# Moving the taps of a depthwise convolution between engines, with finer ring steps and first loads on two queues

## The edit

The taps are split 17 to VectorE, 4 to ScalarE, 10 to GpSimd; TensorE adds all 31. ScalarE copies `conv_in` into two PSUM banks, from which VectorE reads it for all taps but the first. GpSimd's products go to the place of `xs`. `dw_taps` is loaded by ScalarE's queue after sub-layer 3. Fewer filler matmuls stand between the steps of the convolution. In sub-layer 1 the last four steps are multiplied as two pairs, so that ring slots are given back two at a time; the groups of the spatial mixing are laid out to match. The first loads are issued by two queues.

```diff
+U_PAIRS = ((4, 5), (6, 7))
-    PIECES += [("in", q, s, half) for steps, _ in sub[SUPERS] for half in range(2) for s in steps]
+    for steps, _ in sub[SUPERS]:
+        PIECES += [("in", q, s, half) for part in (U_PAIRS if (q, steps[0]) == (1, 4) else (steps,)) for half in range(2) for s in part]
-X_REST_AFTER = 1
+ISSUED_BY_ACT = (1, 3, 5)
+X_REST_BEFORE = 2
-DVE_TAPS, ACT_TAPS, OWN_TAPS = range(0, 14), range(14, 22), range(22, TAPS)
-TAP_SLOTS = 4
+DVE_TAPS, ACT_TAPS, POOL_TAPS = range(0, 17), range(17, 21), range(21, TAPS)
+TAP_SLOTS, POOL_SLOTS = 4, 3
 def sum_order():
+    ready = {j: n + 1 for n, j in enumerate(DVE_TAPS)}
+    ready.update({j: 1 + 1.7 * (n + 1) for n, j in enumerate(POOL_TAPS)})
+    ready.update({j: 1 + 4 * (n + 1) for n, j in enumerate(ACT_TAPS)})
+    return sorted(ready, key=lambda j: (ready[j], j))
...
@@ sync
             load_x(0)
-            load_slab(0)
+            load_slab(sp, 1)
             load_x(1)
-            for j in range(1, SLABS):
-                load_slab(j)
+            load_slab(sp, 3)
             for n in range(1, len(PIECES)):
+                if n in ISSUED_BY_ACT:
+                    continue
...
-                if n == PLACE["in", 5, 0, 0]:
-                    sp.wait_ge(*used.at(("out", 3, N_OUT[3] - 1)))
-                    sp.dma_start(dw_taps[:], params[:, O_DW:]).then_inc(par_loaded, 16)
@@ gpsimd
+                if is_kind(q, "conv"):
+                    pool.wait_ge(taps_loaded, 16)
+                    pool.wait_ge(*turned.at((("in", 4, 0), M[-1])))
+                    for n, j in enumerate(POOL_TAPS):
+                        if n >= POOL_SLOTS:
+                            pool.wait_ge(*tap_added.at(POOL_TAPS[n - POOL_SLOTS]))
+                        pool.tensor_tensor(tap_pool[:, n % POOL_SLOTS], conv_in[:, :, CONV_AT + j:CONV_AT + j + OWN],
+                                           dw[:, :, j:j + 1].broadcast_to([P, KT, OWN]), ALU.mult).then_inc(pool_tap.now(j), 1)
@@ scalar
+            load_slab(act, 0)
+            load_slab(act, 2)
+            for n in ISSUED_BY_ACT:
+                act.dma_start(w_raw[n], weights[weight_row(PIECES[n])]).then_inc(raw_loaded[n], 16)
...
+                if q == 3:
+                    act.wait_ge(*used.at(("out", 3, N_OUT[3] - 1)))
+                    act.dma_start(dw_taps[:], params[:, O_DW:]).then_inc(taps_loaded, 16)
 def scaled_taps():
+                for band in M:
+                    act.wait_ge(*turned.at((("in", 4, 0), band)))
+                    of = conv_in[:, :, tokens(band)].rearrange("p (b k) t -> p b k t", b=2)
+                    act.activation(conv_psum[:, :, :, tokens(band)], of, ACT.Copy).then_inc(conv_copied.now(band), 1)
@@ vector
+                for i, j in enumerate(DVE_TAPS):
+                    of = conv_psum if i else conv_in[:].rearrange("p (b k) t -> p b k t", b=2)
+                    if i == 1:
+                        dve.wait_ge(*conv_copied.at(M[-1]))
+                    if i >= TAP_SLOTS:
+                        dve.wait_ge(*tap_added.at(DVE_TAPS[i - TAP_SLOTS]))
+                    ...
+                    dve.tensor_tensor(halves, of[:, :, :, CONV_AT + j:CONV_AT + j + OWN], weight, ALU.mult).then_inc(dve_tap.now(j), 1)
@@ tensor
+            def u_chunk(part, half):
+                steps = U_PAIRS[part]
+                for band in M:
+                    for j in range(SLABS):
+                        k = SLABS * half + j
+                        for g in range(STRIPS):
+                            piece = ("in", 1, steps[g // 2], half)
+                            at = j * WIDE + (g % 2) * GD
+                            ins = pe.matmul(sums(("in", 1, 2), band)[strip(g), part * GD:(part + 1) * GD], xs[:, k, tokens(band)],
+                                            raw(piece)[:, at:at + GD], start=(k == 0), stop=(k == KT - 1))
+                            if band == M[-1] and j == SLABS - 1 and g % 2:
+                                ins.then_inc(used.now(piece), 1)
...
-                in_chunk(q, 2, 0, nothing, lambda pos: v_moment(pos) if pos < 2 else None)
+                u_chunk(0, 0)
+                u_chunk(0, 1)
+                u_chunk(1, 0)
                 for to in M:
                     mix(to)
-                in_chunk(q, 2, 1, nothing, nothing)
+                u_chunk(1, 1)
@@ convolution
-                keep_awake(7)
+                keep_awake(2)
                 add_taps()
-                keep_awake(3)
+                keep_awake(1)
                 channel_sums(0)
-                keep_awake(5)
+                keep_awake(2)
                 channel_sums(1)
-                keep_awake(9)
+                keep_awake(4)
                 out_chunks(q)
```

More of the change, by code:

```diff
@@ L207, in build_trunk @@
         x_fm = sb("x_fm", [P, KT, SLOTS])
-        xs = sb("xs", [P, KT, SLOTS])
+        xs_at = region(4 * KT * SLOTS)
+        xs = sb("xs", [P, KT, SLOTS], at=xs_at)
         room = region(4 * FT * SLOTS)
@@ L287, in build_trunk @@
         assert cursor[0] <= nc.sbuf_usable_end, (cursor[0], nc.sbuf_usable_end)
-        bank = [ctx.enter_context(nc.psum_tensor(f"bank{i}", [P, WIDE], F32)) for i in range(8)]
+        bank = {i: ctx.enter_context(nc.psum_tensor(f"bank{i}", [P, WIDE], F32)) for i in range(4)}
+        double = ctx.enter_context(nc.psum_tensor("double", [P, 2, WIDE], F32))
+        bank.update({4: double[:, 0], 5: double[:, 1]})
+        bank.update({i: ctx.enter_context(nc.psum_tensor(f"bank{i}", [P, WIDE], F32)) for i in (6, 7)})
+        conv_psum = double[:, :, 0:SLABS * MID].rearrange("p b (k t) -> p b k t", t=MID)
         gains = par[:, O_NORM:O_DW_B].rearrange("p (n k) -> p n k", k=KT)
@@ L300, in strip, with group_of @@
             return slice(BAND * g, BAND * (g + 1))
+        def group_of(g, n):
+            return STRIPS * n + g
         def half_rows(hh):
@@ L377, in build_trunk @@
                             for w in ("eight", "four", "two", "one")])
+        pool_tap = Signal(sem("pool_tap"), POOL_TAPS)
+        conv_copied = Signal(sem("conv_copied"), M)
         xs_first = Signal(sem("xs_first"), range(KT))
@@ L464, in turn_emptied, with load_slab @@
             return turn_copied.at(use)
+        def load_slab(engine, j):
+            at = slice(j * WIDE, (j + 1) * WIDE)
+            engine.dma_start(w_raw[0][:, at], weights[weight_row(PIECES[0])][:, at]).then_inc(slab_loaded[j], 16)
         block = ctx.enter_context(nc.Block())
@@ L499, in _ @@
                         for b in M:
-                            sp.dma_start(s_bias[strip(g), b], sgu_bias[strip(b), 2 * g:2 * g + 2]).then_inc(sgu_loaded, 16)
-                        columns = slice(g * WIDE, (g + 1) * WIDE)
-                        sp.dma_start(sgu_gain[strip(g)], sgu_gain_shift[0, columns].partition_broadcast(BAND)).then_inc(sgu_loaded, 16)
+                            sp.dma_start(s_bias[strip(g), b], sgu_bias[strip(b), g:GROUPS:STRIPS],
+                                         allow_slow_non_contiguous=True).then_inc(sgu_loaded, 16)
+                        for n in range(2):
+                            columns = slice(group_of(g, n) * GD, (group_of(g, n) + 1) * GD)
+                            sp.dma_start(sgu_gain[strip(g), n * GD:(n + 1) * GD],
+                                         sgu_gain_shift[0, columns].partition_broadcast(BAND)).then_inc(sgu_loaded, 16)
                 if n == SHIFT_AFTER:
@@ L505, in _ @@
                     for g in range(STRIPS):
-                        columns = slice(g * WIDE, (g + 1) * WIDE)
-                        sp.dma_start(sgu_shift[strip(g)], sgu_gain_shift[1, columns].partition_broadcast(BAND)).then_inc(shift_loaded, 16)
-                if n == PLACE["in", 5, 0, 0]:
-                    sp.wait_ge(*used.at(("out", 3, N_OUT[3] - 1)))
-                    sp.dma_start(dw_taps[:], params[:, O_DW:]).then_inc(par_loaded, 16)
+                        for n in range(2):
+                            columns = slice(group_of(g, n) * GD, (group_of(g, n) + 1) * GD)
+                            sp.dma_start(sgu_shift[strip(g), n * GD:(n + 1) * GD],
+                                         sgu_gain_shift[1, columns].partition_broadcast(BAND)).then_inc(shift_loaded, 16)
             for band in L:
@@ L612, in copy_turn @@
                 if is_kind(q, "sgu"):
-                    src = turn_bank(use)[:].rearrange("p (k i) -> p k i", i=BAND)
-                    act.activation(g_fm[:, :, tokens(pair)], src, ACT.Copy).then_inc(turn_copied.now(use), 1)
+                    src = turn_bank(use)[:].rearrange("p (n k i) -> p n k i", n=2, i=BAND)
+                    to = g_fm[:, :, tokens(pair)].rearrange("p (n k) i -> p n k i", n=2)
+                    act.activation(to, src, ACT.Copy).then_inc(turn_copied.now(use), 1)
                     return
@@ L901, in convolution @@
             def convolution():
-                dve.wait_ge(par_loaded, 32)
+                dve.wait_ge(par_loaded, 16)
```

(71 more changed lines are left out.)

31 lines of the change are left out of this document (10 added, 21 removed).

## The computation

```python
def swiglu(h, w_gate, w_up, w_down):
    return (jax.nn.silu(h @ w_gate) * (h @ w_up)) @ w_down          # 1024 -> 2 x 2816 -> 1024

def sgu_mixer(h, ...):                                              # layer 0
    u, v = jnp.split(jax.nn.gelu(h @ w_in), 2, axis=-1)             # 1024 -> 2 x 2048
    v = layer_norm(v, ln_g, ln_b)
    mixed = einsum('gts,bcsgd->bctgd', tril(w_spatial), chunks(v)) + bias
    return (u * mixed) @ w_out

def conv_mixer(h, ...):                                             # layer 1
    a, gate = jnp.split(h @ w_pw1, 2, axis=-1)
    y = a * jax.nn.sigmoid(gate)
    y = lax.conv_general_dilated(y, w_dw[:, None, :], window_strides=(1,), padding=[(30, 0)],
                                 feature_group_count=1024) + b_dw   # 31 taps for each channel
    return jax.nn.silu(layer_norm(y, ln_g, ln_b)) @ w_pw2

for i in range(2):
    x = x + 0.5 * rms(swiglu(rms(x), ...));  x = x + rms(mixer_i(rms(x)));  x = x + 0.5 * rms(swiglu(rms(x), ...))
```

## Baseline

| what | value |
|---|---|
| time, median of 3 (lowest) | 607.97 us (607.09) |
| profiled execution: its time, and the span of its slowest core | 607.21 us, 605.4 us |
| TensorE busy, VectorE, ScalarE, GpSimd | 95%, 19%, 15%, 6% of the span |
| HBM read | 178.19 MB; 339 GB/s from 300 to 470 us |
| share of the DMA engines, 180 to 190 us; 240 to 260 us; 260 to 280 us; 300 to 470 us | 0.00; 0.73; 0.95; 1.00 |
| first matmul begins, its third | 6.21 us; 9.99 us, both after waits for weights |
| `conv_in` complete; taps summed | 488.5 us; 515.8 us |
| load of `dw_taps`: issued, landed | 462.1 us, 30.3 us later |
| fillers (`keep_awake`), busy | 1% of the chain that ended last |

### One profiled run, no edit

The page is one execution under the profiler, slowest core; times in us unless marked ns, Lnnn a source line. Parts: engine busy times, 40 slices in busy tenths (PEclk is TensorE's granted clock), DMA queues, the critical chain, the costliest instruction groups (busy, mean ns, idle before and its releaser), DMA issues.

```text
span 605.4 us, 11645 instructions; the slowest of 8 cores (599.0 to 605.4 us)
## 1 busy us (share of the span) xinstructions
PE 576.4 (95%) x5311; PEld 300.4 (50%) x5311; DVE 115.4 (19%) x275; ACT 91.0 (15%) x206; POOL 38.9 (6%) x72
## 2 busy tenths in 40 slices
PE   4999999999999999999999999999998979979995
PEld 1334334353333433345524956365796334835694
DVE  0000000000005112412311103211104158131112
ACT  1211001011000112120100101100101146401010
POOL 1300010000001300001200001200002100020000
PEclk9999999999999999999999999999999979989998
DMA  8999989999644476799999999999999999999991
GB/s 227 340 347 350 294 212 344 338 345 339 238 154 123 155 227 224 216 300 317 342 344 343 345 337 318 333 347 344 345 338 327 332 345 347 340 333 300 334 336 19
DMA packets 29601, 179.21 MB, mean 296 GB/s; under 512 B 6768, under 2 KB 7152, under 8 KB 8176
## 3 DMA queue, kind: packets, MB, share of 16 engines
q1 hardware_dynamic: 29408, 178.41, 88.1%
q10 hardware_dynamic: 144, 0.05, 0.0%
HBM read 178.19 MB, written 0.26 MB: 295 GB/s over the span
## 4 chain that ended last, share of the span: by engine, by line
PE 90%; DMA 6%; DVE 2%; issue 1%; ACT 1%; SPq 0%
PE bank L1139 25%; PE bank L1022 18%; PE bank L1189 17%; PE bank L1041 10%; PE bank L1007 9%; DMA dw_taps<-params 5%; PE bank L1248 4%; PE bank L1125 3%; DMA ring<-weights 1%; PE bank L1370 1%; PE bank L1259 1%; PE bank L1229 0%; PE bank L1057 0%; DVE add_x L823 0%; DVE x_fm L825 0%
## 5 line engine op out<-in xcount | busy, mean ns | idle before, releaser
L1139 PE MATMUL bank<-ring,xs 128*32 128x512 f32 (+3 forms) x1984 | 177.7, 514 | 9.4 <-issue 3.2
L1139 PEld LDWEIGHTS bank<-ring,xs 128*32 128x32 f32 x1984 | 91.8, 110 | 86.5 <-issue 73.4
L1022 PE MATMUL bank<-ring,xs 128*128 128x512 f32 x240 | 111.8, 615 | 7.9 <-DMA ring<-weights 7.9
L1022 PEld LDWEIGHTS bank<-ring,xs 128*128 128x128 f32 x240 | 44.9, 195 | 68.2 <-issue 63.7
L1189 PE MATMUL bank<-ring,h_fm 128*32 128x256 f32 x1408 | 77.7, 379 | 0.0
L1189 PEld LDWEIGHTS bank<-ring,h_fm 128*32 128x32 f32 x1408 | 65.7, 110 | 10.8
L1041 PE MATMUL bank<-ring,h_fm 128*64 128x512 f32 (+1 forms) x176 | 59.8, 602 | 0.0
L1007 PE MATMUL bank<-ring,xs 128*64 128x512 f32 (+1 forms) x256 | 54.8, 571 | 0.0
L1041 PEld LDWEIGHTS bank<-ring,h_fm 128*64 128x64 f32 (+1 forms) x176 | 21.6, 163 | 36.0 <-issue 36.0
L1007 PEld LDWEIGHTS bank<-ring,xs 128*64 128x64 f32 x256 | 17.1, 136 | 35.5 <-issue 34.6
L720 DVE SCALAR_TENSOR_TENSOR h<-bank,pre_inv,gate 128x256 f32<-128x256 f32 (+1 forms) x27 | 12.5, 464 | 115.5 <-ACT gate L606 115.5
(11 more groups left out here) (139 smaller groups left out, 285.0 us busy)
## 6 DMA issues: line engine op xcount, KB each, us to landing
ring<-weights SPq DMA_DIRECT2D x167, 1024.0 KB, 22.3
ring<-weights SPq DMA_DIRECT2D x4, 256.0 KB, 7.9
x_fm<-x_in SPq DMA_DIRECT2D x2, 192.0 KB, 4.3
x_fm<-x_in SPq DMA_DIRECT2D x1, 384.0 KB, 11.5
mix_a<-spatial SPq DMA_DIRECT2D x1, 384.0 KB, 25.4
sgu_gain<-sgu_gain_shift SPq DMA_DIRECT2D x4, 64.0 KB, 3.7
sgu_shift<-sgu_gain_shift SPq DMA_DIRECT2D x4, 64.0 KB, 17.7
out<-x_fm SPq DMA_DIRECT2D x2, 128.0 KB, 2.5
```

Of the source, the lines that this page charges most:

```text
L1022: ins = pe.matmul(sums(phase, unit)[:], xs[:, k, A_TOKENS], raw(piece)[:, j * WIDE:(j + 1) * WIDE], start=(k == 0), stop=(k == KT - 1))
L1139: ins = pe.matmul(to, xs[:, k, tokens(band)], rhs, start=(k == 0 and first == 0), stop=(k == KT - 1 and first + many == len(steps)))
```

## Forecast, written ahead of the run

TensorE, busy nearly throughout, and the DMA engines, without pause from 300 us, bound the end. Room of 6.5 us plus loads earlier by 1.5 (start), about 2 (pairs) and 1.5 (pause) made 11.5 us: 596.5 us, range 591.5 to 602.

## Measured

Run time stayed within half a per cent, up by 0.47%.

| | before | changed |
|---|---|---|
| ratio of the times | 1 | 1.0047, 95% interval 1.0025 to 1.0069 |
| lowest time | 605.73 us | 606.94 us |
| profiled execution: its time, and the span of its slowest core | 607.21 us, 605.4 us | 608.83 us, 607.0 us |

The forecast was 596.5 us. The kernel became slower by half a per cent. (Executions in which some cores ran at a lower granted clock for long are left out of the ratio on both sides; they were 16 of 22 with the changed kernel, so that its plain median, 633.82 us, says little.)

A forecast was written before the change was run, and what follows sets the result against it.

The forecast's parts named there:

- TensorE's 31 additions at 0.43 us take 13.3 us: In the convolution's taps: TensorE adds all 31 products at 0.43 us each, 13.3 us in all.
- the 13 us that the taps were to save: In the convolution: the sum is there some 14 us after conv_in instead of 27.3 us, saving 13 us.
- The loads come forward by 5 us, and TensorE can end 6.5 us sooner even without that: Weight loads: earlier start 1.5, pairs about 2, vanished pause 1.5 us; with loads unchanged the end could still gain 6.5 us.
- room behind the last piece: At the end: last piece lands near 589.3 us, TensorE could end at 591 instead of 597.5 us, 6.5 us gained.
- the pause near 548 us: In the weight loads near 548 us: a pause goes away and brings the loads forward by 1.5 us.
- GpSimd's products take about 1.0 us: In the convolution's taps: GpSimd needs about 1.0 us per product of 512 columns, 10 to 11 us for its ten.
- The feared disturbance of the two engines: Taps: GpSimd and VectorE disturb each other, GpSimd's products over 3 us each, about 611 us total; slower by over 2%: 0.03.
- The table early: In the convolution: loading the taps' table earlier removes VectorE's 3.92 us wait for it.
- Fewer fillers: On TensorE's path: fewer filler matmuls and the two waits of 1.4 us for pieces give another 3 us.
- The first loads save 1 to 2 us: At the kernel's start: the changed first loads shorten TensorE's path by 1 to 2 us.
- The pairs bring the loads forward by about 2 us: Sub-layer 1's last four steps: ring slots given back in pairs bring the weight loads forward by about 2 us.
- The last stage becomes bound by DMA: At the end: TensorE's path shortens by some 17 us, the transfers less, so DMA sets the last stage.

## Afterwards

### Why the prediction was wrong

**The main cause.** The forecast was 11.5 us faster; the kernel is 0.47% slower (interval 0.25% to 0.69%). Two things made it slower instead of faster. Moving nine taps from VectorE's own sum to TensorE made TensorE's additions the limit of the convolution, at 0.86 us each: 31 additions took 26.8 us where 22 and their gaps had taken 20.9, and this ate what the early table had gained. And the new start, with the first loads on two queues, put TensorE 1.6 us behind in the first 190 us, which stayed until the end. With the first loads back on one queue in the old order the kernel took 604.34 to 607.10 us, a ratio of 0.995 (0.9893 to 1.0007) to the kernel before, with the last statistics 2.4 us earlier than in the whole change; with only the early table in the kernel before, the ratio was 0.9945 (0.9918 to 0.9973). A third thing kept 596.5 us out of reach whatever the additions cost: the loads of the weights ended 2 us later than before, not 5 us earlier.

**"TensorE's 31 additions at 0.43 us take 13.3 us": wrong by half, and the step that failed in the convolution.** The rate came from a timeline row of four MATMUL records in 1.88 us, read as four taps. It was two: 22 taps showed as 44 records. Right is 0.86 us for one tap, 26.7 us for all. The same profile held the warning: the 22 additions of before had run from 493.9 to 515.8 us on the slowest core, 22 us, which is near their own cost (22 x 0.86 = 18.9 us) plus a few microseconds at the lower clock. An engine that is already busy for 19 of 22 us can't take 9 more units of the same work and finish earlier. When ten of the 31 additions were left out, with all products still made, the additions ended 9.1 us earlier, 0.87 us for each that remained. Of the 13 us that the taps were to save nothing came: from the last input matmuls to the last addition the changed kernel needs 39.9 us, in the mean of the cores, and the kernel before 38.0.

The Trainium skill, "FP8 and Floating Point Precision", section "TensorE Precision Notes", says that a true FP32 product makes four passes through the array. An estimate from it, with one column a cycle at 2.4 GHz, is 4 x 512 / 2.4 = 853 ns for 512 columns, and the trace agrees with 0.86 us from one tap to the next.

**"The loads come forward by 5 us, and TensorE can end 6.5 us sooner even without that": wrong, and this is the step that carried the number.** The forecast of 11.5 us was this sum: 6.5 us of room behind the last piece, plus 1.5 by the start, 2 by the pairs and 1.5 by a pause that goes away. In the mean of the eight cores the last piece landed at 589.6 us before and at 591.5 us in the changed kernel, 2 us later, and with the first loads back on one queue at 589.5 us again. In all six traces it landed 399.3 to 400.0 us after the transposes of sub-layer 0's output, whatever the convolution did (the kernel before, the changed kernel, and four others that differ from one of these in one thing; in one of the four, two cores with a low clock are left out). So only the start moved the end of the loads. Why the pause near 548 us, which did become shorter on the slowest core (a DMA share of 0.95 instead of 0.73 from 545 to 550 us), brought nothing was not tried.

The room was too large as well. It came from a landing at 589.3 us on the slowest core, read from the mean share of the DMA engines; the piece landed at 591.4 us. In the mean of the cores TensorE ended its last product with weights 4.8 us behind the last landing before the change. With only the early table it was 2.1 us, and with ten additions left out 2.2 us on six cores. From these an estimate of the room is 4.8 - 2.1 = 2.7 us, and the early table alone already used 2.4 of it. In the changed kernel the lag was 3.6 us, so additions at the forecast's price would have brought about 1.5 us more at the end (an estimate, 3.6 - 2.1), not 13.

**"GpSimd's products take about 1.0 us": right.** They took 1.06 us (the first 1.6). VectorE's took 0.69 us next to them, as predicted. The feared disturbance of the two engines did not come: both waited for TensorE, GpSimd 9.1 us and VectorE 9.4 us. With GpSimd's taps left out of the sum, GpSimd no longer had to wait for TensorE and made its ten without a pause, at 1.05 us each.

The Trainium skill, "SBUF — State Buffer", section "SBUF: two separate sides", says that VectorE and GpSimd lock each other out of a shared port pair when a VectorE operation has two SBUF inputs and GpSimd reads SBUF. Here VectorE read conv_in from PSUM for all taps but the first, and the trace agrees as far as it goes: only the first product of GpSimd, which met VectorE's one product from SBUF, took 1.6 us. One product does not show that this was the reason. No run here had VectorE read both inputs from SBUF all through beside GpSimd.

**"The table early": right, 3.9 us foreseen.** From the last input matmuls to the first addition the mean over the cores fell by 4.1 us, with fewer fillers in between. Alone in the kernel before, the early table brought the convolution's output matmuls forward by 4.0 us and the last statistics by 2.4.

**"Fewer fillers": right in size, not in its parts.** With the two waits for pieces they were put at 3 us. From the last addition to the output matmuls the changed kernel needs 2.7 us less, with fewer fillers and fewer steps there; what share is the fillers' wasn't measured. The waits for pieces stayed, since TensorE and the loads were late together: 1.75 us on the slowest core at 481 us, against 1.38 us before.

**"The first loads save 1 to 2 us": the wrong sign.** They cost 1.6 us by 190 us and 2.4 us at the end. The bytes needed first are the same, and the DMA engines are already at 0.85 of their time from 6 to 10 us on the slowest core before the change. The first matmul began 2.2 us later in the mean of the cores, but this cost nothing, since TensorE had waited for the second slab before: the next group of matmuls began at 18.57 us, before at 18.59. What cost was the rest of x. It was issued earlier and yet landed 2.0 us later, while the second queue's pieces of weights moved beside it; on the slowest core it took 15.9 us instead of 11.5. The squares came late, TensorE waited for them (1.45 us on that core), and on two of the eight cores four microseconds at a granted clock of 0.57 or 0.58 followed. Whether the two queues or the new place of x in the order did this was not separated.

The Trainium skill, "DMA: Bandwidth & Descriptors", section "Issuing engines are not separate DMA queues", says that transfers of different engines run on the same 16 DMA engines and interleave, and that issuing on several engines saves only time of the sequencer. By that rule the forecast gain should have been near zero. The traces agree that nothing was gained; the loss of 1.6 us comes on top of it.

**"The pairs bring the loads forward by about 2 us": not seen.** With the four steps in one group again the last piece landed 399.3 us after sub-layer 0's transposes in the mean of six cores (two others ran at a low clock), and with the pairs 399.7 us. The convolution's last input matmuls began 285.6 us after them, with the pairs 285.2. TensorE's waits between 280 and 310 us fell from 2.6 to 0.8 us. Why the waits were longer with the pairs was not tried.

**"The last stage becomes bound by DMA": right, but much sooner than thought, and not in the change as made.** It showed in the two kernels that came out of the convolution earlier. With ten additions left out the output matmuls of the convolution began 9.0 us earlier and the last statistics came only 2.1 us earlier on six cores (two others ran at a mean clock of 0.973); the last output matmuls, 19.28 us in one run before, were spread over 28 us on one core, with waits for weights.

### What to carry to other kernels

Before moving work to an engine, multiply out its present work in that stage: units times the cost of one, held against the length of the stage, and count units by the total number of records (44 for 22 taps), not by one merged row. When weights stream without a pause to the end, a shorter stage in the middle gains only as far as TensorE lags behind the last transfer; measure that distance first, from the landing of the last piece and not from the mean share of the DMA engines. At the start of a kernel, look which of the first loads the engine really waits for, and move nothing ahead of it or beside it: here a first slab that came 2 us late cost nothing, and an input that came 2 us late cost 1.6 us.

### What the runs showed of the hardware

A wait of 1.4 us for a product (at 492.6 us in the changed kernel) left the granted clock at 1.00, while a wait of 3.67 us in the same place before was followed by 0.50 to 0.53 from 494 to 500 us, with two additions in 3.75 us instead of 1.88. The kernel before on core 2, timeline, then busy time by stretch:

```profile
493.87 3.75 PE L1248 MATMUL bank<-tap_dve,ident 128*128 128x512 f32 x4 [3.67 <-DVE tap_dve L945]
494.00:497.00 3.00, 3.00 (x4) 1.30 (x5) 3.00 (x6) 3.00 (x14) 0.00 (x0) 0.50 1.00 330
```

The length of one wait does not settle it. Near 23 us in the changed kernel TensorE waited for the squares, ran a few matmuls of one column and waited again: 1.45 and 0.44 us on core 2, with a granted clock of 0.58 from 24 to 28 us; 1.02 and 0.34 us on core 3, with 0.57; 1.05 and 0.17 us on core 7, with 1.00.

The early table had a second gain that was not foreseen: in the kernel before with only that change the granted clock stayed at 1.00 throughout the additions on core 2, and in the mean of the cores the 22 additions took 19.4 us instead of 20.9.
